# Swapped query copies written by ScalarE and VectorE instead of by DMA in an attention layer

### Which function is being tuned?

```python
    scale = DA_HEAD_DIM ** -0.5
    outs = []
    for qb in range(S // Q_BLOCK):
        q0 = qb * Q_BLOCK
        n_keys = q0 + Q_BLOCK
        s = jnp.einsum('bqhcd,bkhcd->bhcqk', q[:, q0:n_keys], k[:, :n_keys]).astype(F32) * scale
        s = s + _rel_bias(q0, n_keys, rel_table)[None, :, None]
        p = _masked_softmax(s, _chunk_mask(q0, n_keys)[None, None, None])
        a = p[:, :, 0] - lam * p[:, :, 1]
        outs.append(jnp.einsum('bhqk,bkhe->bqhe', a.astype(v.dtype), v[:, :n_keys]))
```

### Which lines change?

The transfers within SBUF that copied the halves of the query tiles crosswise, two for each half of the columns, are gone, and with them their semaphore. ScalarE copies the high part from PSUM twice, into its own half of `q0(comp, 0)` and into the other half of `q0(comp, 1)`; VectorE computes the low part twice, from the same operands, into the halves that are left. The scores wait for the evacuation of the queries instead of for the transfers.

```diff
@@ load queue of SyncE
-            def swap_queries(h, n0):
-                sp.wait_ge(HS[0]["q_evac"], 2 * h + n0 + 1)
-                for rows, other in ((slice(0, HD), slice(HD, P)), (slice(HD, P), slice(0, HD))):
-                    sp.dma_start(q_both(1, other, half(n0)), q_both(0, rows, half(n0))).then_inc(q_swap, 16)
...
                 if not is_first(h):
-                    swap_queries(h, 1)
                     store_o(0, h - 1, 3, P)
...
-                if not final:
-                    swap_queries(h + 1, 0)
                 for pair in (1, 2):
                     store_o(0, h, pair, P)
 
-            swap_queries(0, 0)
-            swap_queries(0, 1)
             heads0(0, 0)
...
@@ copy_piece0 of ScalarE
                     else:
-                        ins = nc.scalar.activation(q0(comp, 0)[comp * HD:(comp + 1) * HD, cols], src, ACT.Copy, scale=SCALE0)
+                        for swapped in range(2):
+                            r0 = (comp + swapped) % 2 * HD
+                            ins = nc.scalar.activation(q0(comp, swapped)[r0:r0 + HD, cols], src, ACT.Copy, scale=SCALE0)
                 ins.then_inc(a0["pj_hi"], 1)
...
@@ lo_piece0 of VectorE
                     else:
-                        ins = nc.vector.scalar_tensor_tensor(q0(comp, 0)[other, cols], src, SCALE0,
-                                                             q0(comp, 0)[own_rows, cols].bitcast(F32),
-                                                             ALU.mult, ALU.subtract)
+                        for dst in (q0(comp, 0)[other, cols], q0(comp, 1)[own_rows, cols]):
+                            ins = nc.vector.scalar_tensor_tensor(dst, src, SCALE0,
+                                                                 q0(comp, 0)[own_rows, cols].bitcast(F32),
+                                                                 ALU.mult, ALU.subtract)
                 ins.then_inc(a0["k_evac" if kind == "k" else "q_evac"], 1)
...
@@ scores0 of TensorE
                 if s % 4 == 0:
                     pe.wait_ge(a0["k_evac"], 2 * h + 1 + s // 4)
-                    pe.wait_ge(q_swap, 32 * (2 * h + 1 + s // 4))
+                    pe.wait_ge(a0["q_evac"], 2 * h + 1 + s // 4)
```

More of the change, by code:

```diff
@@ L168, in q0 @@
         def q0(comp, swapped): return H[:, (2 * swapped + comp) * S:(2 * swapped + comp + 1) * S]
-        def q_both(swapped, rows, cols):
-            return H[rows, 2 * swapped * S:(2 * swapped + 2) * S].rearrange("p (c s) -> p c s", c=2)[:, :, cols].bitcast(F32)
         def k0(p, comp): return H[:, (4 + 2 * p + comp) * S:(5 + 2 * p + comp) * S]
@@ L234, in encoder @@
         h_ready = sem("h_ready")
-        q_swap = sem("q_swap"); ones_set = sem("ones_set"); vec_t = sem("vec_t"); vec_done = sem("vec_done")
+        ones_set = sem("ones_set"); vec_t = sem("vec_t"); vec_done = sem("vec_done")
         dve_seq = sem("dve_seq"); act_seq = sem("act_seq"); pool_seq = sem("pool_seq")
```

### What did one profiled run look like?

One profiled execution on the slowest core, in us unless ns is written; L12 is line 12 of the kernel. 1 busy time (PEld: TensorE's weight loads), 2 busy tenths in 40 slices (PEclk: granted clock), 3 DMA queues, 4 the chain that ended last, 5 costly groups with the idle time before them and its releaser, 6 DMA issues.

```text
span 2932.4 us, 37871 instructions
## 1 busy us (share of the span) xinstructions
PE 2668.8 (91%) x12716; PEld 2189.5 (75%) x12716; DVE 1654.3 (56%) x2830; ACT 1163.9 (40%) x2093; POOL 328.5 (11%) x346
## 2 busy tenths in 40 slices
PE   3899989879999999999997888888699999999996
PEld 2677777767788888887776777777577888888884
DVE  4477777747653443543757777777376233232356
ACT  2365666634512213123454665566245122130323
POOL 0000000001110000160324222222010000000000
PEclk8999999989999999999999999999899999999997
DMA  8233333363342331412331111111633111111122
GB/s 316 74 90 103 111 93 104 92 224 90 101 136 85 90 118 50 137 57 68 117 95 23 28 29 30 29 27 43 220 90 87 57 50 50 43 50 50 50 80 79
DMA packets 333440, 254.17 MB, mean 87 GB/s; under 512 B 41192, under 2 KB 303639, under 8 KB 332319
## 3 DMA queue, kind: packets, MB, share of 16 engines
q1 hardware_dynamic: 317518, 194.21, 22.9%
q0 software_dynamic: 14736, 50.34, 5.6%
q10 hardware_dynamic: 1088, 8.39, 0.7%
HBM read 215.12 MB, written 33.59 MB: 85 GB/s over the span
## 4 chain that ended last, share of the span: by engine, by line
PE 63%; DVE 13%; ACT 11%; issue 9%; DMA 3%; DVEq 0%; ACTq 0%; SPq 0%; POOL 0%
PE PA L1693 31%; PE SC L1693 26%; DVE H L1219 2%; DVE soft L1608 2%; ACT H L749 2%; DVE W L1128 1%; ACT X L1054 1%; ACT X L765 1%; PE TB L1700 1%; DMA x_rows<-in_x 1%; ACT W L702 1%; PE SC L1801 1%; PE VB L1785 1%; DVE X L1630 1%; DMA attention_out<-ostage 1%
## 5 line engine op out<-in xcount | busy, mean ns | idle before, releaser
L1693 PE MATMUL PA<-U,W 128*128 128x512 f32 x3840 | 950.3, 402 | 81.5 <-DVE W L1128 44.4
L1693 PEld LDWEIGHTS PA<-U,W 128*128 128x128 f32 x3840 | 726.0, 191 | 251.9 <-issue 57.2
L702 ACT ACTIVATE W<-raw 128x1024 fp32r<-128x1024 f32 (+2 forms) x262 | 260.1, 994 | 816.4 <-PE PA L1693 390.1
L1693 PE MATMUL SC<-U,W 128*128 128x512 f32 x2064 | 481.1, 391 | 4.0 <-DVE W L1128 3.7
L1693 PEld LDWEIGHTS SC<-U,W 128*128 128x128 f32 x2064 | 387.2, 188 | 90.2 <-DVE W L1128 4.9
L1128 DVE TENSOR_TENSOR W<-raw,W 128x1024 fp32r<-128x1024 f32 (+2 forms) x262 | 315.4, 1204 | 99.6 <-ACT W L702 98.3
L1693 PE MATMUL PA<-H,W 128*128 128x512 f32 x1536 | 358.6, 392 | 3.2 <-DVE W L1128 3.2
L1693 PE MATMUL SC<-H,W 128*128 128x512 f32 x1536 | 354.4, 390 | 0.0
L1693 PEld LDWEIGHTS PA<-H,W 128*128 128x128 f32 x1536 | 288.5, 189 | 64.3 <-DVE W L1128 3.6
L1693 PEld LDWEIGHTS SC<-H,W 128*128 128x128 f32 x1536 | 288.4, 188 | 60.7 <-issue 1.0
L1392 DVE SCALAR_TENSOR_TENSOR X<-PA,aff,X 128x512 f32 (+1 forms) x80 | 60.0, 750 | 211.5 <-PE PA L1693 211.5
(11 more groups left out here) (221 smaller groups left out, 3037.3 us busy)
## 6 DMA issues: line engine op xcount, KB each, us to landing
raw<-in_ffn_w SPq DMA_DIRECT2D x160, 512.0 KB, 4.0
ada<-in_ada_w POOLq DMA_DIRECT2D x80, 512.0 KB, 4.6
U<-attention_out SPq DMA_DIRECT2D x4, 3584.0 KB, 17.5
raw<-in_da_w_qkv SPq DMA_DIRECT2D x24, 512.0 KB, 5.2
ada_first<-in_ada_w ACTq DMA_DIRECT2D x4, 2048.0 KB, 18.1
H<-H SPq DMA_DIRECT2D x32, 256.0 KB, 5.3
attention_out<-ostage SPq DMA_DIRECT2D x32, 256.0 KB, 2.9
raw<-in_da_w_o SPq DMA_DIRECT2D x16, 512.0 KB, 4.0
```

Of the source, the lines that this page charges most:

```text
L702: nc.scalar.activation(W[:, slot, 0, 0:kt * P], raw[:, slot, 0:kt * P], ACT.Copy).then_inc(w_hi, 1)
L1693: ins = mm(bank, W[:, slot, a, kt * P:(kt + 1) * P], moving(b, kt)[:, cols], start=kt == first and (a, b) == SPLIT[0], stop=kt == last and ...
```

### How fast was the old version?

| | before |
|---|---|
| median of 3 runs | 2935.59 us (2934.04 to 2938.52) |
| the profiled execution | 2934.04 us |
| its span | 2932.4 us |
| TensorE matmuls busy | 2668.8 us (91%) |
| VectorE busy | 1654.3 us (56%) |
| ScalarE busy | 1163.9 us (40%) |
| GpSimd busy | 328.5 us (11%) |
| in 92 to 595 us (the heads of layer 0), busy: TensorE, VectorE, ScalarE | 452.0, 353.8, 290.7 of 503 us |

### What did the forecast say?

It took the chain of waits through both query pieces to bound layer 0's heads, TensorE being 90% busy: seven heads of 4.61 us, 32.3 us, cut to 27 for slack, less 3.5 us: 23.5 us slower, 2959 us, range 2945 to 2970.

### What happened to the run time?

The kernel now needs 1.3% more time.

The changed kernel takes 2974.9 us (median of 4 runs, 2972.01 to 2975.18) against 2936.51 us before (median of 4, 2934.04 to 2938.52): 38.4 us slower, ratio 1.013 with a 95% interval of 1.0115 to 1.0144. The profiled execution took 2974.53 us with a span of 2972.8 us, 40.4 us more than the span before.

What follows compares the result with a forecast made beforehand.

Steps and rivals of the forecast that it cites:

- The path that it named, in series through both engines: Layer 0, seven later heads: the chain of waits runs through both query pieces, ScalarE, VectorE, then TensorE; 32.3 us added.
- the discount of a sixth for slack between the steps: Seven later heads of layer 0: some slack between steps takes a sixth of the 32.3 us, which leaves 27 us.
- TensorE's clock: Layer 0 heads: the prediction's sum held no term for it.
- the transfer's 5.03 us wait in the first head: First head, first scores: wait goes, 5 us saved, second piece gives back 1 to 2; all that transfers cost TensorE.
- the two engines' extras add up: Seven later heads: ScalarE's and VectorE's doubled work adds 2.57 us on the first query piece, 2.04 us on the second.
- The way named for the other side: Layer 0: VectorE and ScalarE absorb the extra in idle time, only the 5 us remain, 2931 us; faster 0.05.

### Why was the prediction wrong in its size?

The kernel got 38.4 us slower, from 2936.5 to 2974.9 us. The main cause is that the added evacuation of the queries stands in series with VectorE's maximum and TensorE's scores: at full clock each middle head takes 4.9 us longer, 67.9 against 63.0 us, and nothing of it is absorbed. The 67.9 us are those of the filled kernel, which is the changed kernel with superfluous matmuls in the two longest waits of TensorE in a head, so that its clock stays up. ScalarE's second copies of the high parts alone, with the low parts still swapped by transfers, made a head 1.9 us longer and the kernel 13.3 us slower; VectorE's second low parts alone made it 3.0 us longer and the kernel 22.8 us slower; 1.9 and 3.0 are the 4.9. The six middle heads of the filled kernel were still 29.4 us slower together.

The prediction was 23.5 us slower, 2959 us, at most 2970. The path that it named, in series through both engines, held; two of its steps failed: the discount of a sixth for slack between the steps, and TensorE's clock, which it put at nothing. Step by step:

- That the transfer's 5.03 us wait in the first head would go, and that 1 to 2 us of it would be given back there, 3.5 us net: right in the wait, and near in the net by luck. Counted from its first query copies, this head's first scores come 5.0 us earlier. The longer evacuation of its second query piece then costs 2.6 us, more than the 1 to 2 us, but the 48 matmuls between the two are 1.8 us shorter, as the old wait had brought the clock down to half (granted clock 0.50) and the new kernel runs them at full. Up to the query copies for the next head, the head is 5.0 us shorter; 1.1 us of it are missing from the 3.9 us by which it is ahead in the times of the trace, as its first copies start later. The prediction called that wait all that the transfers cost TensorE; they cost it this clock too.
- That the two engines' extras add up, since VectorE waits for the last of ScalarE's four copies of a query piece: right. VectorE waits 1.87 instead of 0.66 us, then works 2.79 instead of 1.39 us. The size, 2.57 us for the one piece and 2.04 us for the other, 4.61 us a head, was nearly right: it was 4.9 us.
- That slack between the steps would take a sixth: wrong. The reason given, TensorE busy 90% of the stage, speaks against any catching up; the discount had no row behind it. With the waits filled, six heads lose 4.9 us each and the last one 5.5 us, 34.9 us in place of 27. Of the 8 us missed, 5.4 us are this discount (32.3 less 26.9 us), and the other 2.6 us are the size of a head, put at 4.61 us.
- TensorE's clock had no term in the sum: this is the other 8.3 us, of which 5.5 us lie in the heads. The change lets TensorE wait 3.0 to 3.1 us before one set of scores in each of the six middle heads, and 2.1 to 2.2 us before one set of transposes in five of them. Behind the wait of 2.1 us the granted clock falls to half in all five, behind that of 3.1 us in four of the six (in two of the six when the change was timed again). Behind a 2.1 us wait, four 128x512 score matmuls take 2.06 us instead of 1.17 us. One such place, in windows:

```profile
core 0: us, PE busy (x) PEld busy (x) DVE busy (x) ACT busy (x) POOL busy (x), PEclk, DMA share, GB/s
324.00:328.00 4.00, 1.88 (x10) 1.31 (x9) 3.79 (x14) 1.27 (x4) 0.00 (x0) 0.96 0.62 179
328.00:332.00 4.00, 4.00 (x16) 3.25 (x15) 1.25 (x3) 2.04 (x6) 0.00 (x0) 0.61 0.02 4
332.00:336.00 4.00, 4.00 (x20) 3.29 (x19) 3.93 (x13) 1.83 (x5) 0.00 (x0) 1.00 0.00 0
```

In these windows of the changed kernel TensorE is busy 1.88 of 4 us, the next 4 us run at a mean clock of 0.61, between the levels of 2.4 and 1.2 GHz, and then it is back at full. Before the change the same stretch of a head had full clock throughout. With the waits filled, the middle heads lost 29.4 instead of 34.1 us and the last head 5.5 instead of 6.3 us, which gives the clock 4.7 + 0.8 = 5.5 us. That is less than the 13.4 us by which the same 1875 matmuls of the middle heads were busy longer (365.6 against 352.2 us): this suggests that most of the lengthening fell into time in which TensorE would have waited. Another 2.8 us fell in the output projection, where 48 matmuls behind a wait that stood there before too ran at half clock in part (granted clock 0.50 from 680.5 to 686 us). Timeline of TensorE, first before, then the changed kernel:

```profile
643.74 11.22 PE L1693 MATMUL SC<-U,W 128*128 128x512 f32 x48 [2.97 <-DVE W L1128]
```

```profile
680.46 13.81 PE L1684 MATMUL SC<-U,W 128*128 128x512 f32 x48 [3.13 <-DVE W L1118]
```

A filled kernel had that too in one of its two traces, so it isn't owed to the waits in the heads, and whether it is the change's at all is not shown. Timed on one chip, the filling was worth 8.35 us by the medians and 3.6 us between the profiled executions. The Trainium skill, "TensorE: Matmul & The Clock Gate", section "HAM oscillation — how this bites in real kernels", describes a wait that comes back between bursts of matmuls and sends the clock to half each time, and by that the trace agrees: it shows half clock in every middle head of the change and in one of six before. In the page's case the waits are for transfers and 3 to 5 us long; here waits for VectorE of 2.1 us were enough, and in two heads one of 3.0 or 3.1 us was not.

The parts give 34.9 - 3.9 + 8.3 = 39.3 us of the 40.4 us by which the spans differ; the last 1.1 us lie behind the layer's output projection and were not traced to a cause.

The way named for the other side, that the two engines absorb the extra in their idle time (VectorE is busy only 70% of the stage), was not what happened. That idle time lies where VectorE waits for ScalarE or TensorE, not where the extra work was put. Where ScalarE's part of the work was moved off the path it did cost little: with ScalarE's second copies made beside VectorE's subtractions and VectorE released before them, the kernel took 2950.1 us, 25 us less than the change, and still 12 us more than the kernel with the transfers on the same chip. (The change was timed on another chip.)

### What carries over to other kernels?

An engine that is busy 70% of a stage is not free for 30% of it: ask what its next instruction releases. If the added work stands right in front of what a nearly saturated engine waits for, count all of it, in every turn, and give no discount for slack without a row that shows the slack. Then look at the waits of TensorE that result and add a term for its clock: ScalarE's half of this change left the clock in the middle heads as it was, VectorE's half brought it down in two of the six, and both together in all six.

A transfer that nobody waits for is cheap, whatever its latency. The transfers that swapped the halves took 5.3 us to land (median), and TensorE stood still for one of the 32 of them, for 5.0 us; the instructions that replaced them were on the path in every head.

### What did the runs show of the hardware?

- The clock fell in the changed kernel behind waits of 2.1 us in the middle of otherwise dense work. With ScalarE's extra copies alone, where the waits at these places were 1.6 us at most, it didn't fall there. With VectorE's extra subtractions alone the wait before the scores was 1.8 to 1.9 us, and the clock fell behind it in two of the six middle heads. In the changed kernel itself eight score matmuls behind a wait of 3.09 us took 2.21 us, at full clock. So the length of one wait doesn't decide it.
- Superfluous matmuls in TensorE's waits made the kernel faster: 21 more in a head, and 8.35 us less by the medians on the same chip, 3.6 us less between the profiled spans.
- A 64x512 copy on ScalarE took 0.60 us from PSUM and 0.64 us from SBUF (four in 2.39 us, two in 1.27 us).
